# Six constant products and an earlier low half in the conditioning stage of a hybrid encoder layer

### What does this kernel compute?

```python
ada = silu(c) @ ada_w + ada_b                       # 1024 -> 6 * 1024
shift1, scale1, gate1, shift2, scale2, gate2 = split(ada, 6)
h = rms_norm(x, norm_mix_w) * (1.0 + scale1) + shift1   # 512 x 1024
u = h @ w_in                                        # 512 x 8448
...
x = x + gate1 * mix
h = rms_norm(x, norm_ffn_w) * (1.0 + scale2) + shift2
x = x + gate2 * ffn
return rms_norm(x, final_norm_w)
```

### What does the change do?

It adds six products of constants between `ada(4)` and `row(2)`, moves `row(4)` behind the second panel's first twelve products, and on VectorE makes the low part of the second panel's first half ahead of the second pair of conditioning sums.

```diff
@@ VectorE
             first_low(0)
             first_low(1)
             low_rest()
+            low_first_half()
             conditioned(1)
-            low_first_half()
             first_low(2)
             first_low(3)
             low_rest()
@@ TensorE
             units = [[begin("rw", m) for m in range(2)]]
-            for _ in range(16):
-                mm(units[0][0][:, 0:256], ident, cst[:, 0:256])
+            def constants_alone(count):
+
+                for _ in range(count):
+                    mm(units[0][0][:, 0:256], ident, cst[:, 0:256])
+
+            constants_alone(16)
             pe.wait_ge(s_ca_wide, 1)
             row(0)
             transposes((0, 1))
             row(1)
             ada(0)
             ada(4)
+            constants_alone(6)
             row(2)
             first = [first_half(0)]
             unit_part(first[0], 0, units[0], (0,))
...
             transposes((2, 3))
             ada(1)
             ada(5)
-            row(4)
             units.append([begin("rw", 2 + m) for m in range(2)])
             first.append(first_half(1))
             unit_part(first[1], 1, units[1], (0, 1))
+            row(4)
             row(5)
             transposes((4, 5))
             ada(2)
```

### Where does the old version spend its time?

The page is one execution under the profiler, slowest core; times in us unless marked ns, Lnnn a source line. Parts: engine busy times, 40 slices in busy tenths (PEclk is TensorE's granted clock), DMA queues, the critical chain, the costliest instruction groups (busy, mean ns, idle before and its releaser), DMA issues.

```text
span 1107.7 us, 17175 instructions
## 1 busy us (share of the span) xinstructions
PE 1074.0 (97%) x7161; PEld 867.9 (78%) x7161; DVE 610.5 (55%) x830; ACT 455.0 (41%) x575; POOL 28.8 (3%) x46
## 2 busy tenths in 40 slices
PE   7999999999999999999999999999999999999997
PEld 5788767788887787787777778888888888878885
DVE  3387884566525469748655388663434533342336
ACT  5522652323333466755555464471222122323233
POOL 0100001000000000020000110000000000000000
PEclk9999999999999999999999999999999999999999
DMA  9977534211107331186321495304343423232301
GB/s 340 308 234 256 168 96 146 73 47 50 59 22 249 112 114 67 40 263 240 109 73 49 143 332 178 127 20 152 114 152 114 145 83 113 78 105 86 101 14 76
DMA packets 106773, 145.37 MB, mean 131 GB/s; under 512 B 3252, under 2 KB 86440, under 8 KB 106696
## 3 DMA queue, kind: packets, MB, share of 16 engines
q1 hardware_dynamic: 93544, 109.25, 29.9%
q0 software_dynamic: 5664, 21.38, 5.8%
q10 hardware_dynamic: 7488, 13.63, 3.3%
HBM read 128.53 MB, written 15.73 MB: 130 GB/s over the span
## 4 chain that ended last, share of the span: by engine, by line
PE 82%; DVE 9%; ACT 4%; DMA 2%; issue 1%; SPq 1%; ACTq 0%; POOL 0%; DVEq 0%
PE bank L2170 80%; DVE Z L1424 1%; DVE q_lev L1424 1%; DMA qk<-early_out 1%; DMA cond<-in_ada_w 1%; DVE near L1913 1%; DVE wlo L1424 1%; DVE SC L1424 1%; DVE mg L1424 1%; ACT gate_row L917 0%; DVE qk L1424 0%; PE bank L2726 0%; DVE ang L1427 0%; ACT whi L902 0%; SPq L788 0%
## 5 line engine op out<-in xcount | busy, mean ns | idle before, releaser
L2170 PE MATMUL bank<-hhi,whi 128*128 128x512 f32 (+1 forms) x800 | 319.2, 399 | 2.8 <-ACT gate_row L917 2.2
L2170 PE MATMUL bank<-hlo,whi 128*128 128x512 f32 (+1 forms) x800 | 309.3, 387 | 0.0
L2170 PE MATMUL bank<-hhi,wlo 128*128 128x512 f32 (+1 forms) x800 | 309.3, 387 | 0.0
L1424 DVE TENSOR_TENSOR wlo<-raw,whi 128x2048 fp32r<-128x2048 f32 (+1 forms) x80 | 166.3, 2079 | 245.5 <-ACT whi L902 242.6
L902 ACT ACTIVATE whi<-raw 128x2048 fp32r<-128x2048 f32 (+1 forms) x76 | 135.4, 1782 | 236.3 <-PE bank L2170 183.5
L2170 PEld LDWEIGHTS bank<-hhi,whi 128*128 128x128 f32 x800 | 150.9, 189 | 42.0 <-issue 6.6
L2170 PEld LDWEIGHTS bank<-hhi,wlo 128*128 128x128 f32 x800 | 150.9, 189 | 31.2
L2170 PEld LDWEIGHTS bank<-hlo,whi 128*128 128x128 f32 x800 | 151.1, 189 | 28.7 <-issue 0.7
L2170 PE MATMUL bank<-whi,d_hi 128*128 128x512 f32 x160 | 63.2, 395 | 1.2 <-DVE hid L1424 1.2
L2170 PE MATMUL bank<-whi,d_lo 128*128 128x512 f32 x160 | 63.1, 395 | 0.0
L2170 PE MATMUL bank<-wlo,d_hi 128*128 128x512 f32 x160 | 63.1, 395 | 0.0
(11 more groups left out here) (366 smaller groups left out, 1550.6 us busy)
## 6 DMA issues: line engine op xcount, KB each, us to landing
raw<-in_w_in SPq DMA_DIRECT2D x33, 1024.0 KB, 5.9
raw<-in_f_in SPq DMA_DIRECT2D x22, 1024.0 KB, 5.0
raw<-in_ada_w SPq DMA_DIRECT2D x16, 1024.0 KB, 5.3
early_out<-gate_row ACTq DMA_DIRECT2D x52, 256.0 KB, 2.3
raw<-in_f_out SPq DMA_DIRECT2D x11, 1024.0 KB, 5.0
cond<-in_ada_w SPq DMA_DIRECT2D x8, 1024.0 KB, 10.7
sg<-early_out POOLq DMA_DIRECT2D x4, 1536.0 KB, 11.0
raw<-in_w_out SPq DMA_DIRECT2D x4, 1024.0 KB, 5.0
```

Source lines behind the costliest of these rows:

```text
L1424: return v.tensor_tensor(out_, a, b, op)
L2170: return t.matmul(out_, lhsT, rhs, start=start, stop=stop, skip_group_check=True)
```

### How long did it take before?

| | before |
|---|---|
| time, median of 3 | 1108.6 us |
| the profiled execution, time | 1109.49 us |
| its span | 1107.7 us |
| TensorE (PE) busy | 1074.0 us, 97% |
| VectorE (DVE) busy | 610.5 us, 55% |
| ScalarE (ACT) busy | 455.0 us, 41% |
| granted TensorE clock, mean | 0.995 |
| chain that ended last | 82% PE, 9% DVE, 4% ACT, 2% DMA |

### Did it help?

Change in run time: -0.18%.

The changed kernel takes 1106.78 us, the median of 20 runs (1105.01 to 1112.37), against 1108.8 us (1107.32 to 1112.83) for the kernel before in the same comparison: ratio 0.9982, 95% interval 0.9974 to 0.9990. That is 2.0 us, or 1.1 to 2.9 us. The profiled execution took 1105.78 us with a span of 1104.0 us and a mean granted clock of 0.998; the one of before had 1107.7 us and 0.995. So this pair of traces differs by 3.7 us, more than the medians do. Two executions of the kernel before in the comparisons further down took 2064 and 2814 us; they stand outside every ratio and count.

What follows compares the result with a forecast made beforehand. TensorE, 97% busy, was taken as the bound: 1.6 us at the first gap, 3.8 us in all with the clock held, about 2 us if it falls; predicted 1105.2 us, range 1103.6 to 1108.0.

Steps and rivals of the forecast that it cites:

- The first gap: Ahead of row(2), 2.98 us idle behind a load: six constant products end near 21.3, clock held, 1.6 us saved.
- The constants beside the moves: Six constant products ahead of row(2) counted as 1.6 us, within 3.8 us saved in all with both moves.
- The second gap: Ahead of the second panel's twelve products: TensorE arrives near 28.7, low half ends near 29.5, about 0.8 us idle stays.
- The end with a held clock: Row groups four and five end near 34.4 instead of 38.2 if the clock holds: 3.8 us saved in all.
- The clock across it: Across the second gap's remaining idle: held, 3.8 us saved in all; fallen, 1.6 to 1.9 us lost, about 2 us remain.
- VectorE's order: Second panel's low half, made at 30.72 after the sums, moved ahead of them, starts after ScalarE's high half, ends near 29.5.
- The carry to the end: Loads of the third panel and later have room (DMA share 0.6 to 0.8 from 45 us), so the gain should reach the end.

### Why was the prediction right or wrong?

The forecast was 1105.2 us, faster by over 0.2% at 0.66. The kernel became faster by 2.0 us, 0.18%, about three fifths of the 3.4 us forecast: inside the range, but in the class "within 0.2%", which had 0.25, and the interval (0.10% to 0.26%) reaches into both. The direction and the path held; the size did not.

**The main cause.** The gain is made in the first 50 us, where TensorE idles less and runs less of the time at half clock. It is smaller than forecast because TensorE still starts the second panel's first products behind a gap of 1.2 to 1.3 us, and its clock fell behind that gap in two of three traces, which takes back nearly half of what the stage gains; the rest is lost behind the stage. The stage runs from the third group of conditioning products, row(2), to the last `ada` sums, and took 26.59 us before. The changed stage was traced three times, once in a kernel that adds constant products only far behind it:

| clock behind the gap | stage | gain | from the gap's end to the stage's end |
|---|---|---|---|
| 1.00 | 23.32 us | 3.27 us | 14.99 us |
| 0.67 | 25.37 us | 1.22 us | 16.50 us |
| 0.63 | 24.84 us | 1.75 us | 16.57 us |

So a fallen clock costs 1.5 to 1.6 us of the 3.3. The second trace also lost 0.5 us ahead of the gap's end, because its loads landed later. The whole executions show a mixture as well: a mean clock of 0.998 or more in 8 of 20 runs and in 3 of 12 of a second comparison, while none of 52 runs of the kernel before (1108.0 to 1112.6 us) had over 0.996. The change measured 0.9982 and 0.9981 in the two comparisons.

With no gap left, because the six added constant products were taken out and only the two moves stood, the kernel came to 0.9972 (0.9961 to 0.9983); with the gap filled by three more constant products, to 0.9976 (0.9967 to 0.9985). Both intervals overlap that of the change (0.9974 to 0.9990), so that these are better is indicated by the ratios and explained by the traces, not proved by the times. Nor is the gap all: filled, the stage gained 3.38 us in a trace, but the ratio is worth 2.7 us. How often the clock falls behind the gap, and so how much of the missing 1.4 us is due to it, is not measured.

**The first gap: right.** Six constant products were to end before row(2)'s load lands and save 1.6 us. They ended at 20.83, the load came at 21.28, and row(2) with its six products took 2.71 us in place of 4.15: 1.44 us. With these products as the only change the stage was 1.33 us shorter, and the kernel took 0.9982 of the time, as much as the whole change measured.

**The constants beside the moves: not weighed.** The prediction counted 1.6 us for the constants and came to 3.8 us for the whole, and did not ask what the moves would give alone. By its own dates TensorE without the constants would come 1.6 us after 28.7, near 30.3, to a low half that is ready at 29.5; so they would buy 0.8 us and not 1.6. The second panel's low half cannot be there before its load (near 26.9 us) and the two passes behind it (1.06 and 1.22 us); a TensorE that is 1.4 us early only waits for it. With the moves alone TensorE comes just when the low half is ready, has no idle time there, and the stage gains 3.21 us; with the constants as well it gains 3.27 at best. So the constants bought 0.06 us in that pair of traces, and a gap across which the clock may fall.

**The second gap: mis-sized.** The prediction put the remaining idle time at about 0.8 us, TensorE arriving at 28.7 and the low half ending at 29.5. It measured 1.30 us. Counted from the start of row(2), TensorE arrived as forecast (7.03 us behind it, 6.94 forecast), the low half ended 0.33 us later than forecast (8.07 against 7.74), and another 0.26 us passed until TensorE started.

**The end with a held clock: met in part by luck.** The two groups of conditioning products behind the twelve, row(4) and row(5), were to end near 34.4 and ended at 34.41 in the trace with the held clock. But all of that trace ran 0.48 us earlier from row(2)'s load on; without that the gain was 3.3 us and not 3.8, as the gap was 0.5 us longer than forecast.

**The clock across it: the step that failed.** The two cases were 3.8 us with a held clock and about 2 us with a fallen one. The forecast of 3.4 us lies nearly eight tenths of the way to the held one, for which no row gave a reason: both gaps of the kernel before, 2.98 and 1.47 us, had been followed by a clock of 0.59. The traces show both cases, held once and fallen twice, with gains of 3.27, 1.22 and 1.75 us, and the measured 2.0 us lies nearer to the fallen ones. The Trainium skill, "TensorE: Matmul & The Clock Gate", section "Part 1: The HAM clock gate", names two levels for the clock of a core that works alone, half and full rate, and says that the point at which it switches up varies between runs of one kernel. The traces agree on the levels: but for the records at a switch, products start 0.23 or 0.43 us apart. What varies here is the fall, with 1.00 or 0.67 in one program behind the same 1.3 us gap.

**VectorE's order: right by the traces.** The low half ahead of the sums was worth 0.68 us of gap. With that move undone the kernel took 0.9988 of the time (0.9979 to 0.9997), which fits but overlaps the interval of the change.

**The carry to the end: right.** 3.27 us of constant products put behind the stage made the kernel slower by 3.4 us (fastest runs) to 3.9 us (medians).

**What stays open.** Some executions lose time later: the changed kernel in one trace at 355 to 365 us (clock 0.92 and 0.73 with TensorE busy), the one with VectorE's order undone at the same place (0.97 and 0.69), the one with the gap filled at 523 to 534 us (2.6 us idle, clock 0.87 and 0.81). The one trace of the kernel before has no such spell at these places, but its runs spread by 5 us as well. Whether the change makes these spells more frequent was not settled, and neither was what starts them.

### What carries over to other kernels?

Before you fill idle time ahead of one wait, look for the next wait that the engine will reach: if that is a load with its own date, arriving earlier only turns one gap into another. Here moving work that could be made ready into the gap gave in the traces nearly all that the whole change gave (3.21 of 3.27 us), and dummy products gave something only where the work behind them was not bound elsewhere (1.33 us alone). When a gap of a microsecond or two stands ahead of a busy TensorE, plan with both clocks and read the spread of the runs and their clocks: one trace shows one draw.

### What did the runs show of the hardware?

A gap of 1.2 to 1.3 us, behind 0.95 us of products with one column each, was enough for the clock to fall in two traces and not in a third. One near 2 us was followed by a fall in its one trace, and three of the 11 runs of that kernel had a mean clock of 0.998 or 0.999, so it seems not always to do it.

The fall comes only when TensorE is busy again, and not at a fixed distance. In the second trace of the changed kernel TensorE had idled up to 30.17, ran six product records at 0.39 to 0.49 us, and went to 0.63 us only at 31.69, when it had been busy for 1.5 us. In the third trace of this stage it had idled up to 29.98 and was at 0.63 us at 30.53.

The clock also fell without any gap, to a mean of 0.73 from 360 to 365 us, while TensorE was busy for all 5.00 us. Ahead of it stood eight products whose operands have 8 partitions and not 128, at 356.80 to 358.9; from 359.53 the records took 0.63 us. The trace with VectorE's order undone shows the same at the same products (0.69). The kernel before ran through them and the products behind them at 1.00, as five other traces did, so these products alone do not bring it about.
